# Attention bias rows: from nine broadcast loads per head pair to on-chip rows spread by VectorE shuffles

### Which function is being tuned?

```python
def forgetting_attend(q, k, v, cq, ck, qpos, kpos):
    # logit[t,s] = q.k/sqrt(dh) + c[t] - c[s], causal mask s <= t; c = cumulative log-forget
    s = jnp.einsum('bqhd,bkhd->bhqk', q, k).astype(jnp.float32) * SCALE
    bias = jnp.transpose(cq, (0, 2, 1))[..., :, None] - jnp.transpose(ck, (0, 2, 1))[..., None, :]
    mask = kpos[None, :] <= qpos[:, None]
    s = jnp.where(mask, s + bias, -jnp.inf)
    p = jax.nn.softmax(s, axis=-1)
    return jnp.einsum('bhqk,bkhd->bqhd', p.astype(v.dtype), v)
```

### What was edited?

The bias rows of all heads are brought on chip once: `rows_s` holds the sample rows of all eight streams and 16 heads, one per partition, and `rows_p` (the space of `mask_t`) the 16 prompt rows, eight times over. For each pair VectorE spreads the rows of its two heads with shuffles inside each group of 32 partitions, and turns both row tiles on by two heads. The sample rows take the way straight from `ncs` in place of the way through DRAM. GpSimd masks as before, in two parts, and no longer waits for a load there; the load of the cached values follows the masking of the prompt bias.

```diff
--- before.py
+++ after.py
@@ -59,6 +59,9 @@
 CHUNK = 1024
 NCHUNK = DFF // CHUNK
 BATCH_KEYS = PAST // P
+HEAD_ROW = [[h] * 32 for h in range(2)]
+PAIR_ROWS = [[16 * half] * 16 + [16 * half + 1] * 16 for half in range(2)]
+NEXT_PAIR = [(r + 2) % 16 + r // 16 * 16 for r in range(32)]
 SCOL = PAST + P
 
 
@@ -140,7 +143,6 @@
 
     ncp_dram = nc.dram_tensor("ncp_dram", [H, SEQ], F32, kind="Internal").ap()
     xres_dram = nc.dram_tensor("xres_dram", [TT, P, D], F32, kind="Internal").ap()
-    ncs_dram = nc.dram_tensor("ncs_dram", [PAIRS, BD, 2, SCOL], F32, kind="Internal").ap()
 
 
     BASE = (nc.sbuf_base + 63) // 64 * 64
@@ -220,6 +222,7 @@
     col_f = place("col_f", [P, P], F32)
     cnt_f = place("cnt_f", [P, HIST], F32)
     mask_t = place("mask_t", [P, 2, P], F32)
+    rows_p = mask_t[:, :, :].rearrange("p a b -> p (a b)")
     mx = place("mx", [P, 6], F32)
     nmx = place("nmx", [P, 6], F32)
     esum = place("esum", [P, 6], F32)
@@ -256,6 +259,7 @@
     pt_p = place("pt_p", [P, 2, P + SEQ], F32)
     pt_s = place("pt_s", [P, 2, SCOL], F32)
     o_nat = place("o_nat", [P, 2, P], F32)
+    rows_s = place("rows_s", [P, SCOL], F32)
     assert at[0] <= LIMIT, (at[0], LIMIT)
 
     sg_a = place("sg_a", [P, 2, T], F32, R)
@@ -357,7 +361,10 @@
         tp_free = sems("tp_free", 2)
         s_full = sems("s_full", 4)
         kc_landed, vc_landed = sem("kc_landed"), sem("vc_landed")
-        bias_landed = sem("bias_landed")
+        rows_landed = sem("rows_landed")
+        bias_p_spread = sem("bias_p_spread")
+        bias_s_spread = sem("bias_s_spread")
+        rows_turned = sem("rows_turned")
         bias_ready = sem("bias_ready")
         max_ready = sem("max_ready")
         nmx_ready = sem("nmx_ready")
@@ -1351,7 +1358,8 @@
                 if attend:
                     if not later(a):
                         act.wait_ge(pool_stored, 144)
-                        act.wait_ge(nc_stored, 144)
+                        act.wait_ge(nc_stored, 16)
+                        act.wait_ge(rows_landed, 144)
                         act.wait_ge(logf_stored, 32)
                     turned_prompt(a)
                     exp_sample(a, 0)
@@ -1885,6 +1893,21 @@
             last.then_inc(ncs_ready, 1)
 
 
+            def spread_prompt(a):
+                if later(a):
+                    dve.wait_ge(rows_turned, a * 2)
+                    dve.sem_inc(dve_waited, 1)
+                for h in range(2):
+                    last = nc.vector.stream_shuffle(bias_p[:, h, :], rows_p, HEAD_ROW[h])
+                last.then_inc(bias_p_spread, 1)
+
+            def spread_sample(a):
+                for half in range(2):
+                    last = nc.vector.stream_shuffle(bias_s[:, half, :], rows_s[:, :], PAIR_ROWS[half])
+                last.then_inc(bias_s_spread, 1)
+                nc.vector.stream_shuffle(rows_p, rows_p, NEXT_PAIR).then_inc(rows_turned, 1)
+                nc.vector.stream_shuffle(rows_s[:, :], rows_s[:, :], NEXT_PAIR).then_inc(rows_turned, 1)
+
             def keys_back(a):
                 dve.wait_ge(tp_full[0], a * 5 + 1)
                 if later(a):
@@ -1981,6 +2004,7 @@
                 if attend:
                     keys_in(a, 0)
                     normalise_prompt(a)
+                    spread_prompt(a + 1)
                 slot(n + 2, more)
                 if attend:
                     keys_in(a, 1)
@@ -1998,12 +2022,16 @@
                 if attend:
                     out_prompt(a)
                     out_sample(a)
+                    spread_sample(a + 1)
 
             slot(U_HP, 0)
             slot(U_HP + 1, 0)
             slot(U_HP + 2, 0)
             slot(U_HP + 3, 0)
             keys(0, 0)
+            dve.wait_ge(rows_landed, 144)
+            spread_prompt(0)
+            spread_sample(0)
             slot(U_HP + 4, 0)
             slot(U_HP + 5, 0)
             head_pair(U_HP + 6, 0, 1, 1, True)
@@ -2493,30 +2521,25 @@
             last.then_inc(q_zero, 1)
             pool.wait_ge(ncs_ready, 2)
             for b in range(BD):
-                pool.dma_start(ncs_dram[:, b, :, :],
-                               ncs[H * b:H * (b + 1), :]).then_inc(nc_stored, 16)
+                lane = 32 * (b % 4) + H * (b // 4)
+                pool.dma_start(rows_s[lane:lane + H, :], ncs[H * b:H * (b + 1), :]).then_inc(rows_landed, 16)
+            pool.wait_ge(nc_stored, 16)
+            pool.dma_start(rows_p, ncp_dram.unsqueeze(0).broadcast_to([P // H, H, SEQ])).then_inc(rows_landed, 16)
             load_keys(0)
-            pool.wait_ge(nc_stored, 144)
-
-            def load_bias(a):
-
-                pool.dma_start(bias_p[:, :, :],
-                               ncp_dram[bass.ds(a * 2, 2), :].unsqueeze(0).broadcast_to([P, 2, SEQ])
-                               ).then_inc(bias_landed, 16)
-                for half in range(2):
-                    for b in range(4):
-                        src = ncs_dram[bass.ds(a, 1), 4 * half + b, :, :]
-                        src = src.rearrange("o h n -> h o n").broadcast_to([2, QS, SCOL])
-                        pool.dma_start(bias_s[32 * b:32 * b + 32, half, :], src).then_inc(bias_landed, 16)
-                pool.wait_ge(bias_landed, a * 144 + 144)
+
+            def mask_prompt(a):
+                pool.wait_ge(bias_p_spread, a + 1)
                 pool.sem_inc(pool_waited, 1)
-
                 nc.gpsimd.affine_select(out=bias_0[:, :, :], in_=bias_p[:, :, 0:P], compare_op=ALU.is_ge,
                                         fill=MASKED, base=0, pattern=[[0, 2], [-1, P]],
                                         channel_multiplier=1).then_inc(bias_ready, 1)
                 nc.gpsimd.affine_select(out=bias_p[:, :, P:SEQ], in_=bias_p[:, :, P:SEQ], compare_op=ALU.is_ge,
                                         fill=MASKED, base=0, pattern=[[0, 2], [-1, P]],
                                         channel_multiplier=1).then_inc(bias_ready, 1)
+
+            def mask_sample(a):
+                pool.wait_ge(bias_s_spread, a + 1)
+                pool.sem_inc(pool_waited, 1)
                 nc.gpsimd.tensor_tensor(bias_s[:, :, PAST:SCOL], bias_s[:, :, PAST:SCOL], mask_new[:, :, :],
                                         ALU.add).then_inc(bias_ready, 1)
 
@@ -2533,18 +2556,19 @@
                 pool.dma_start(vs_v[:, cols], v_nat[:, 2, :]).then_inc(v_stored, 16)
 
             pool.wait_ge(dve_const, 11)
-            load_bias(0)
             load_values(0)
+            mask_prompt(0)
+            mask_sample(0)
             with pool.Fori(0, 7) as a:
                 store_rows(a)
                 pool.wait_ge(tp_full[0], a * 5 + 3)
                 pool.wait_ge(tp_full[1], a * 5 + 3)
                 load_keys(a + 1)
-                pool.wait_ge(max_ready, a * 6 + 6)
-                load_bias(a + 1)
+                mask_prompt(a + 1)
                 pool.wait_ge(s_full[1], a * 2 + 2)
                 pool.sem_inc(pool_waited, 1)
                 load_values(a + 1)
+                mask_sample(a + 1)
             store_rows(7)
```

### Where does the old version spend its time?

How to read it: one execution, slowest core, us unless ns; L and a number is a source line. 1 busy time by engine, 2 the same in 40 slices (tenths; PEclk the granted TensorE clock), 3 DMA queues, 4 the chain that set the end, 5 groups by cost and what they waited for, 6 DMA issues and landing times.

```text
span 1912.3 us, 27726 instructions
## 1 busy us (share of the span) xinstructions
PE 1891.8 (99%) x10438; PEld 1749.7 (91%) x10438; DVE 1086.2 (57%) x1454; ACT 767.2 (40%) x1046; POOL 248.8 (13%) x304
## 2 busy tenths in 40 slices
PE   8999999999999999999999999999999999999998
PEld 8999999999999998887989889899798898998986
DVE  5664444434333424446784765956847758568556
ACT  5444444443323323335443433534434435344332
POOL 1553233311010102000010000100100001001000
PEclk9999999999999999999999999999999999999999
DMA  7458778854434446534595584673944936738641
GB/s 203 132 137 210 179 197 156 204 139 126 132 122 131 124 132 221 165 116 138 154 233 162 134 220 119 157 210 88 233 147 112 248 122 153 204 95 205 204 153 66
DMA packets 222988, 305.18 MB, mean 160 GB/s; under 512 B 16337, under 2 KB 139441, under 8 KB 221200
## 3 DMA queue, kind: packets, MB, share of 16 engines
q1 hardware_dynamic: 195056, 235.98, 42.0%
q0 software_dynamic: 27808, 67.55, 15.8%
HBM read 278.52 MB, written 10.23 MB: 151 GB/s over the span
## 4 chain that ended last, share of the span: by engine, by line
PE 96%; DVE 2%; DMA 1%; ACT 1%; issue 0%; DVEq 0%; SPq 0%; POOLq 0%; ACTq 0%
PE ps L611 20%; PE ps L612 19%; PE ps L613 19%; PE ps L1087 7%; PE ps L1088 7%; PE ps L1089 7%; PE ps L637 4%; PE ps L638 4%; PE ps L639 4%; PE ps L792 1%; DMA x_raw<-in_w_ff_dram 1%; PE ps L856 0%; PE ps L807 0%; PE ps L780 0%; DMA x_raw<-x_raw 0%
## 5 line engine op out<-in xcount | busy, mean ns | idle before, releaser
L611 PE MATMUL ps<-ht_hi,w_hi 128*128 128x384 f32 x2000 | 675.8, 338 | 3.7 <-DVE acc_b L2276 3.1
L613 PE MATMUL ps<-ht_hi,w_lo 128*128 128x384 f32 x2000 | 669.3, 335 | 0.0
L612 PE MATMUL ps<-ht_lo,w_hi 128*128 128x384 f32 x2000 | 669.2, 335 | 0.0
L1669 DVE TENSOR_TENSOR w_lo<-w_raw,w_hi 128x1024 fp32r<-128x1024 f32 x181 | 232.2, 1287 | 341.5 <-ACT w_hi L1172 341.3
L611 PEld LDWEIGHTS ps<-ht_hi,w_hi 128*128 128x128 f32 x2000 | 376.0, 188 | 9.6 <-issue 9.0
L612 PEld LDWEIGHTS ps<-ht_lo,w_hi 128*128 128x128 f32 x2000 | 376.1, 188 | 0.5
L613 PEld LDWEIGHTS ps<-ht_hi,w_lo 128*128 128x128 f32 x2000 | 376.0, 188 | 0.1
L1172 ACT CAST w_hi<-w_raw 128x1024 fp32r<-128x1024 f32 x181 | 189.5, 1051 | 288.0 <-PE ps L613 217.2
L2208 DVE TENSOR_TENSOR w_lo<-w_raw,w_hi 128x1024 fp32r<-128x1024 f32 x170 | 207.0, 1222 | 130.0 <-ACT w_hi L1582 129.2
L1582 ACT CAST w_hi<-w_raw 128x1024 fp32r<-128x1024 f32 x170 | 178.4, 1052 | 235.2 <-PE ps L613 121.4
L2208 DVE TENSOR_TENSOR w_lo<-x_raw,w_hi 128x1024 fp32r<-128x1024 f32 x159 | 193.7, 1222 | 103.1 <-ACT w_hi L1582 98.7
(11 more groups left out here) (317 smaller groups left out, 1956.1 us busy)
## 6 DMA issues: line engine op xcount, KB each, us to landing
w_raw<-in_w_ff_dram SPq DMA_DIRECT2D x136, 512.0 KB, 6.5
w_raw<-in_w_in_dram SPq DMA_DIRECT2D x130, 512.0 KB, 8.7
x_raw<-in_w_ff_dram SPq DMA_DIRECT2D x120, 512.0 KB, 6.7
w_raw<-in_w_out_dram SPq DMA_DIRECT2D x32, 512.0 KB, 4.5
kc<-in_cache_k_dram POOLq DMA_DIRECT2D x8, 1024.0 KB, 13.1
vc<-in_cache_v_dram POOLq DMA_DIRECT2D x8, 1024.0 KB, 11.6
w_raw<-in_w_attn_up_dram SPq DMA_DIRECT2D x16, 512.0 KB, 3.7
w_raw<-in_w_ff_dram POOLq DMA_DIRECT2D x14, 512.0 KB, 6.7
```

The source lines that it names most:

```text
L611: pe.matmul(out, wh[:, k, cols], x_hi[:, kk, :], start=(kk == 0), stop=False)
L612: pe.matmul(out, wh[:, k, cols], x_lo[:, kk, :], start=False, stop=False)
L613: last = pe.matmul(out, wl[:, k, cols], x_hi[:, kk, :], start=False, stop=(kk == k_last))
L1669: nc.vector.tensor_tensor(w_lo[:, u % RING, :], w_raw[:, u % RAWS, :], f32(w_hi[:, u % RING, :]), ALU.subtract).then_inc(lo_ready, 1)
```

### How long did it take before?

| | before |
|---|---|
| median of three runs | 1913.54 us (1912.66 to 1914.16) |
| the profiled execution: time, and span in the trace | 1913.86 us, 1912.3 us |
| TensorE matmul (PE) busy | 1891.8 us, 99% |
| VectorE (DVE) busy | 1086.2 us, 57% |
| ScalarE (ACT) busy | 767.2 us, 40% |
| GpSimd (POOL) busy | 248.8 us, 13% |
| granted TensorE clock, mean | 0.997 |
| `bias_s` loads | 64 of 48 KB, median 6.5 us to landing |
| `bias_p` loads | 8 of 256 KB, median 5.1 us to landing |
| chain that ended last, by engine | PE 96%, DVE 2%, DMA 1%, ACT 1% |

### What was expected?

TensorE was taken to bound the attention, having waited only 0.5 us for other engines. At most 0.5 us gained, nothing or up to 1 us lost at the start: no change, 1913.6 us, range 1911.8 to 1915.8.

### What happened to the run time?

About level: a run takes 0.19% more time than it did.

With the change the kernel took 1916.86 us (median of 11 runs, 1914.52 to 1918.75), against 1913.45 us before (11 runs beside them, 1912.45 to 1915.63). The ratio is 1.0019, with a 95% interval of 1.0011 to 1.0027: slower by about 3.4 us. The profiled execution took 1916.86 us, with a span of 1915.1 us.

What follows compares the result with a forecast made beforehand.

Steps and rivals of the forecast that it cites:

- the tight place: Start of the attention: VectorE's split of a weight unit at 141.47 us; 1.4 us left before TensorE would be delayed.
- the wait for the row loads and six shuffles: VectorE ahead of that split: row-load wait replaced by stores until 137.00, then six shuffles ending near 139.5 us.
- which waited for ScalarE: Start of the attention: the split at 141.47 us waited for ScalarE and ended at 142.70; shuffles finish before it.
- the 0.2% to which the prediction gave 0.92: Whole kernel: time within 0.2% of before, chance 0.92; faster by more 0.03, slower by more 0.05.
- its sum: Whole kernel: nothing gained beyond 0.5 us, nothing lost or up to 1 us at the start.
- the removed loads give nothing: Attention, 120 to 420 us: 72 loads and GpSimd's 68.3 us of waits are off TensorE's path; gain at most 0.5 us.
- the shuffles fit: VectorE, each head pair: six shuffles, 1920 elements per partition, 2.5 us, fit into idle times of 1.56 and 3.19 us.
- Its parts: VectorE, each head pair: shuffles take about 0.8 us after the scalings and 1.7 us at the pair's end.
- The rival named in the prediction: Start: shuffles at four times the price, split at 148.2, 4.1 us late, 1918 us; slower by over 0.2% given 0.05.

### Why was the prediction wrong: a load that was taken as fixed had moved into a full stretch of DMA?

- **The main cause.** The change lets GpSimd issue the first load of cached values, 1 MB, at 129.41 us in place of 151.63 us. The diff puts that load ahead of the first pair's masking, and the waits for the stores and for nine bias loads that stood in front of it are gone. From 130 to 140 us the DMA engines were already 95% busy, and the weight unit that ScalarE awaited was in flight. It came in at 144.06 in place of 140.38 us, and TensorE waited 3.01 us for its split into a high and a low part. With that one load put back to about 150 us and all the rest of the change kept, the kernel took 1913.15 us, ratio 1.0001 (0.9992 to 1.0010) to the kernel before; with the load merely put behind the first masking, at 138.56 us, it took 1913.44 us; the kernel before with that one load made early took 1918.71 us, ratio 1.0027 (1.0017 to 1.0037). The load is enough for the loss, and nothing else in the change is needed for it.
- **The step that failed.** The prediction (no change, 1913.6 us, at most 1915.8) found the tight place rightly, the split at 141.47 us with 1.4 us to spare, but counted only what VectorE would have to do ahead of it, the wait for the row loads and six shuffles, and so put the loss at nothing, or up to 1 us. It took the time at which ScalarE's part of the unit is ready as given: "which waited for ScalarE". One step further back the trace of the kernel before says that ScalarE waited 6.10 us there for the weights, so the place hung on DMA. And the diff moves a 1 MB load into exactly that wait; the description of the change, by which that load follows the masking, holds inside the loop and not for the first pair. At the 257 GB/s of that stretch in the trace before, 1 MB is 4.1 us; less the 1.4 us to spare, that is an estimate of 2.7 us of waiting, which the prediction could have made. At the 280 GB/s measured after, it is 3.7 and 2.3 us. Measured were 3.01 us of waiting, and 1.4 us of slow matmuls behind it. The ratio of 1.0019 still lies within the 0.2% to which the prediction gave 0.92; that is the luck of a small loss, for neither term is in its sum.
- **The size.** The wait has a tail. In the profile after, the unit starts 3.2 us later than it could have, and its 24 matmuls take 5.59 us (146.51 to 152.10) in place of 4.16, because the clock is granted at half for 3 us behind the wait. Together that is 4.6 us. This execution stood 0.7 us ahead at 128 us, so 3.87 us of lag are seen at the first pair's scores, 169.59 against 165.72 us. The span is only 2.8 us longer: about 1 us comes back between the attention and the end. With the early load alone in the kernel before, the same sum is 4.9 us, and the span of that profile is 5.4 us longer. So the delay at the attention is nearly the same in both, and what each profile gains or loses behind it lies in a stretch that neither edit touches. Why the medians differ by 5.9 us there and by 3.4 us here is open; the runs of one kernel differ by 2.6 to 4.8 us among themselves.
- **Right: the removed loads give nothing.** The prediction said that TensorE waits only 0.5 us in the attention, so that at most this could be gained. 72 loads and 68.3 us of GpSimd's waits fell away in the attention, and a head pair still takes 34.90 us, since TensorE never waited for that bias. The change with the value load put back tests this together with the added shuffles, and it is neither faster nor slower within 0.1%.
- **Right: the shuffles fit.** The prediction priced the six shuffles of a pair at 2.5 us; the first six took 2.66 us (136.60 to 139.26). Its parts, 0.8 us behind the scalings and 1.7 us at the pair's end, do not follow from its own price (0.67 and 1.85 us); the first six took 0.70 and 1.96 us. The Trainium skill, page "VectorE: DVE Perf Modes", section "The perf-mode tier table", gives STREAM_SHUFFLE only the basic rate (1x) for bf16 and fp32, with about 2400 ns for 2048 elements beside bf16; the trace agrees, with 447 ns for 256 elements and 601 ns for 384, that is 1.2 ns per added element. At a pair's end they run ahead of the split, which moves by about 1.5 us (250.77 to 256.17 us, less the lag of 3.9) without a wait on TensorE (one pair, read at its end); the prompt's biased scores come 2.9 us earlier instead (257.30 to 258.26, less the same lag).
- **The rival named in the prediction did not happen.** Its strongest case for a loss, 1918 us, was a shuffle at four times its price, which would have ended the spreads at 147 us; they ended at 139.3, with VectorE idle for 5.88 us behind them.

The Trainium skill, page "DMA: Bandwidth & Descriptors", section "Issuing engines are not separate DMA queues", says that transfers run on the same 16 DMA engines and interleave, whichever engine started them. The trace agrees: a load from GpSimd's queue pushed back a weight load that SyncE had issued at 113.57 us, 16 us before it, from 26.2 us to 30.5 us from issue to landing.

### What carries over to other kernels?

When a change takes a wait out of an engine's program, or moves a load ahead of one, list what stands behind that wait: every load there starts earlier, and each has to be set against the transfers that are in flight then. Follow a tight place back until the releaser is no longer an engine; if it ends at a DMA and the DMA share of that stretch is near 1, the spare time there is counted in bytes (here 1.4 us, against 3.7 us for 1 MB). If such a load has to stay, issue it later: here 9 us later, 0.8 us before the awaited weights were in, was enough.

### What did the runs show of the hardware that was not expected?

- After a wait of 3.01 us TensorE ran at half the granted clock (1.2 in place of 2.4 GHz) from 146.4 to 149.4 us; a matmul of 384 columns then started every 0.32 us in place of 0.17. That adds 1.4 us to a wait of 3.0. In the kernel before with the early value load, a wait of 3.05 us was followed by 5.81 us for 24 matmuls, 1.65 us over the usual 4.16.
- The masks of the shuffles cost almost nothing: each LOAD_MASK_SELECT of the sample rows' spreads took 8 to 24 ns, and shuffles of 384 elements follow each other every 0.50 us although each is shown as 0.60 us long.
